# HGRN layer of a hybrid encoder step: turns, outputs and state updates of two time tiles placed between projection tiles

**Trace summary.** One profiled execution on the slowest core, in us unless ns is written; L12 is line 12 of the kernel. 1 busy time (PEld: TensorE's weight loads), 2 busy tenths in 40 slices (PEclk: granted clock), 3 DMA queues, 4 the chain that ended last, 5 costly groups with the idle time before them and its releaser, 6 DMA issues.

```text
span 1746.2 us, 26730 instructions
## 1 busy us (share of the span) xinstructions
PE 1251.7 (72%) x12028; PEld 830.0 (48%) x12028; DVE 455.1 (26%) x826; ACT 371.6 (21%) x756; POOL 64.2 (4%) x66
## 2 busy tenths in 40 slices
PE   6999987889856646656665799988485565664664
PEld 5777766764443323323332578774342332332332
DVE  3456444431331101101110248612511110110111
ACT  3244122123111111111111232523121111111112
POOL 0000003200000000000000001100000000000000
PEclk9999986669878888878888899987688888788888
DMA  6243010016859999999999141034789999999993
GB/s 254 97 143 113 1 37 4 3 62 253 356 214 421 420 420 421 420 421 421 420 422 394 53 145 49 1 121 151 329 346 420 419 420 421 421 420 420 422 420 146
DMA packets 72541, 473.23 MB, mean 271 GB/s; under 512 B 5601, under 2 KB 15073, under 8 KB 53601
## 3 DMA queue, kind: packets, MB, share of 16 engines
q1 hardware_dynamic: 70112, 466.68, 65.7%
q0 software_dynamic: 2304, 4.72, 0.8%
HBM read 468.28 MB, written 6.77 MB: 272 GB/s over the span
## 4 chain that ended last, share of the span: by engine, by line
PE 51%; DMA 30%; SPq 7%; DVE 5%; issue 5%; ACT 2%; DVEq 0%; ACTq 0%; POOLq 0%
DMA arena<-in_wu 25%; PE ps L1578 17%; PE ps L2022 8%; SPq L439 7%; PE ps L1965 5%; PE ps L2051 4%; DMA arena<-in_wg 4%; DVE arena L948 3%; PE ps L2041 2%; PE ps L2127 1%; DVE h L948 1%; PE ps L1907 1%; PE ps L1615 1%; PE ps L1974 1%; PE ps L1831 1%
## 5 line engine op out<-in xcount | busy, mean ns | idle before, releaser
L1578 PE MATMUL ps<-uT,arena 128*128 128x288 f32 x1216 | 309.1, 414 | 0.8 <-DVE uT L948 0.8
L2022 PE MATMUL ps<-arena,xn 128*32 128x256 f32 x2048 | 164.6, 491 | 156.9 <-issue 119.2
L1578 PEld LDWEIGHTS ps<-uT,arena 128*128 128x128 f32 x1216 | 234.0, 194 | 67.1 <-issue 2.2
L2022 PE MATMUL ps<-arena,uT 128*32 128x256 f32 x2048 | 163.8, 489 | 122.5 <-issue 85.9
L948 DVE TENSOR_TENSOR uT<-uT,ps 64x256 f32<-64x256 f32 (+1 forms) x72 | 30.2, 424 | 745.7 <-ACT uT L854 679.0
L2022 PEld LDWEIGHTS ps<-arena,xn 128*32 128x32 f32 x2048 | 90.9, 140 | 233.1 <-issue 218.4
L2022 PEld LDWEIGHTS ps<-arena,uT 128*32 128x32 f32 x2048 | 90.9, 139 | 196.1 <-issue 179.5
L2041 PE MATMUL ps<-arena,uT 128*32 128x256 f32 x2048 | 125.5, 385 | 21.3 <-issue 18.2
L863 ACT ACTIVATE xn<-ps 32x256 f32<-32x256 f32 x256 | 96.0, 375 | 199.3 <-PE ps L2041 106.9
L854 ACT ACTIVATE uT<-ps 64x256 f32<-64x256 f32 x64 | 24.1, 376 | 495.1 <-PE ps L2022 495.1
L2051 PE MATMUL ps<-xn,uT 128*128 128x512 f32 (+1 forms) x192 | 92.9, 609 | 18.9 <-DVE h L948 15.6
(11 more groups left out here) (340 smaller groups left out, 1154.4 us busy)
## 6 DMA issues: line engine op xcount, KB each, us to landing
arena<-in_wg SPq DMA_DIRECT2D x64, 2048.0 KB, 34.5
arena<-in_wu SPq DMA_DIRECT2D x64, 2048.0 KB, 31.0
arena<-in_wd SPq DMA_DIRECT2D x64, 2048.0 KB, 34.7
arena<-in_wA SPq DMA_DIRECT2D x11, 2048.0 KB, 8.2
arena<-in_wC SPq DMA_DIRECT2D x8, 2048.0 KB, 8.9
arena<-in_w_out_ab SPq DMA_DIRECT2D x4, 2048.0 KB, 7.7
arena<-in_w_out_c SPq DMA_DIRECT2D x2, 2048.0 KB, 11.7
xn_rows<-xn SPq DMA_DIRECT2D x4, 512.0 KB, 8.4
```

What stands on the lines that cost most here:

```text
L1578: m_ = MM(ps[:, banks[t % len(banks)], 0:TOK], ring[s][:, k, (t % 4) * P:(t % 4 + 1) * P], uT[:, k, :], start=(k == 0), stop=(k == KD - 1))
L2022: m_ = MM(ps[SLOTS * g:SLOTS * (g + 1), 2 + n % 2, 0:H2], x[:, k, SLOTS * q:SLOTS * (q + 1)], w[s][:, k, H2 * (g % 2):H2 * (g % 2 + 1)], s ...
```

**Timings so far.**

| what | value |
|---|---|
| median of 3 runs | 1747.25 us (1745.58 to 1747.4) |
| profiled execution, its own time | 1748.02 us |
| its span in the trace | 1746.2 us |
| TensorE matmul busy | 1251.7 us (72%) |
| VectorE, ScalarE, GpSimd busy | 455.1, 371.6, 64.2 us |
| chain that ended last: TensorE, DMA | 51%, 30% |
| granted TensorE clock, mean | 0.847 |
| HBM | 468.28 MB read, 272 GB/s over the span |

**Reference program.**

```python
def hgrn_mixer(u, s0, lb, w, j, block):
    q, fz, i, gz = split_cols(u @ w['w_in_c'][j], ...)
    q = jax.nn.silu(q)
    f = lb + (1.0 - lb) * jax.nn.sigmoid(fz)
    o, s_new = scan_blocks(hgrn_block, s0, (q, 1.0 - f, i, jnp.log(f)), block)
    o = rms_norm(o, w['hgrn_norm'][j]) * jax.nn.silu(gz)
    mix = o.reshape(bsz, l, -1) @ w['w_out_c'][j]
```

**Change tried.** The last 8 projection tiles (24 to 31, the output gate) now use banks 0 and 1 alone. Banks 2 and 3 serve the turns, outputs and gains of time tiles 0 and 1, of which one piece stands behind each of these 8 projection tiles. Keys and values of a time tile are transposed and copied one after the other, as two parts. Time tile 2 stays behind the projection, with its turns in banks 4 to 7, its output in banks 0 and 1 and its gain in banks 2 and 3. The first state update stands on VectorE between the masked products of time tiles 1 and 2, the other two behind them. The token rows of time tile 1 lie in the third ring slot, and the sample's state is loaded once projection tile 23 is done. The waits follow this order; SyncE's output-projection loads still wait for the last projection tile.

```diff
@@ -51,6 +51,8 @@
 
 AT_FORGET = HEADS + 3
 HG_STEPS = [(i, n) for i in range(TILES) for n in range(1 + sum(b < LEN[i] for b in LEVELS))]
+HG_TILE = 3 * HEADS
+HG_KEPT = [sum(1 for step in HG_STEPS if step[0] <= i) for i in range(TILES)]
 STEP_AT = [2 * HEADS + j * (2 * HEADS - 1) // (len(HG_STEPS) - 1) for j in range(len(HG_STEPS))]
 LAST_BANKS = [6, 2, 0]
 NOWHERE = 1.0e6
@@ -244,7 +246,7 @@
         hQ = [hQ0, xn_tile[1], take(cur, ARENA, 8, DEC_SEQ)]
         hK = [hK0, xn_tile[2], take(cur, ARENA, 8, DEC_SEQ)]
         hDec = [cvt_flat[:, 8 * (DEC_SEQ + q):8 * (DEC_SEQ + q + 1)] for q in range(TILES)]
-        tok_rows = [(hKt, hVt), (hE, hEq)]
+        tok_rows = [(hKt, hVt), (at(2 * KD * GROUP + 2048, 8, P), at(2 * KD * GROUP + 3072, 8, P))]
         hS = [at(2 * KD * GROUP, 8, P), at(2 * KD * GROUP + 1024, 8, P)]
         lbv = sb("lbv", [P, 6, HEADS])
 
@@ -486,8 +488,9 @@
             for g in range(3, C_GROUPS):
                 sp.wait_ge(S["proj_ps"], (AB_GROUPS + g - 2) * 4)
                 sp.dma_start(ring[g % 3].rearrange("p a b -> p (a b)"), ins["wC"][g]).then_inc(S[f"ring{g % 3}"], 16)
+            sp.wait_ge(S["proj_ps"], (AB_GROUPS + 6) * 4)
+            sp.dma_start(hS[1], ins["st_hgrn"].rearrange("h k v -> k h v")).then_inc(S["state_loaded"], 16)
             sp.wait_ge(S["proj_ps"], (AB_GROUPS + C_GROUPS) * 4)
-            sp.dma_start(hS[1], ins["st_hgrn"].rearrange("h k v -> k h v")).then_inc(S["state_loaded"], 16)
             for g in range(2):
                 load_rows(ring[g], ins["w_out_c"], g, S[f"out_loaded{g}"])
             for n, name in enumerate(("hgrn_p", "hgrn_s")):
@@ -890,17 +893,21 @@
                     nc.scalar.activation(hEq[:, :, 0:L], hEq[:, :, 0:L], ACT.Exp)
                     nc.scalar.activation(hDec[i], hg[:, :, c0 + L - 1], ACT.Exp).then_inc(S["hg_ex"], 1)
 
-            def hg_rows(i):
+            def hg_rows(i, part):
 
                 L = LEN[i]
-                kt, vt = tok_rows[i % 2]
-                act.wait_ge(S["hg_tr"], i + 1)
-                if i == 1:
-                    act.wait_ge(S["hg_in"], TILES)
-                elif i == 2:
-                    act.wait_ge(S["hg_y"], 1)
-                nc.scalar.activation(kt[0:L], bank(4, 8, P, n=2)[0:L], ACT.Copy)
-                nc.scalar.activation(vt[0:L], bank(6, 8, P, n=2)[0:L], ACT.Copy).then_inc(S["hg_acc"], 1)
+                act.wait_ge(S["hg_tr"], 2 * i + part + 1)
+                if i == 2:
+                    act.wait_ge(S["hg_y"], 2)
+                src = bank(4 + 2 * part if i == 2 else 2, 8, P, n=2)
+                nc.scalar.activation(tok_rows[i % 2][part][0:L], src[0:L], ACT.Copy).then_inc(S["hg_acc"], 1)
+
+            def hg_result(i):
+
+                L, c0 = LEN[i], AT[i]
+                act.wait_ge(S["hg_y"], 2 * i + 1)
+                src = bank(0 if i == 2 else 2, 8, P, n=2)
+                nc.scalar.activation(hcat[:, :, c0:c0 + L], src[:, :, 0:L], ACT.Copy).then_inc(S["hg_out"], 1)
 
             act.wait_ge(S["decay_in"], 1)
             nc.scalar.activation(lbv[:, 1:3, :], lbv[:, 1:3, :], ACT.Exp).then_inc(S["decay_act"], 1)
@@ -909,24 +916,23 @@
                 part, hd = t // HEADS, t % HEADS
                 dst = (hg, hq, hv, hz)[part]
                 fn = (ACT.Sigmoid, ACT.Silu, ACT.Copy, ACT.Silu)[part]
-                nc.scalar.activation(dst[:, hd, :], ps[:, t % 4, 0:TOK], fn).then_inc(S["proj_evac"], 1)
+                b = t % 4 if t < HG_TILE else t % 2
+                nc.scalar.activation(dst[:, hd, :], ps[:, b, 0:TOK], fn).then_inc(S["proj_evac"], 1)
                 if t == AT_FORGET:
                     act.wait_ge(S["decay_in"], 2)
                     nc.scalar.activation(hg, hg, ACT.Ln).then_inc(S["decay_act"], 1)
-
+                if t >= HG_TILE:
+                    i, part = divmod(t - HG_TILE, 4)
+                    if part < 2:
+                        hg_rows(i, part)
+                    elif part == 2:
+                        hg_result(i)
                 for (i, n), at_tile in zip(HG_STEPS, STEP_AT[:1] + STEP_AT):
                     if at_tile == t and n < sum(b < LEN[i] for b in LEVELS):
                         hg_exps(i, n)
-            for i in range(TILES):
-                L = LEN[i]
-                c0 = AT[i]
-                if i == 0:
-                    hg_rows(0)
-                if i + 1 < TILES:
-                    hg_rows(i + 1)
-                act.wait_ge(S["hg_y"], i + 1)
-                nc.scalar.activation(hcat[:, :, c0:c0 + L], bank(2, 8, P, n=2)[:, :, 0:L], ACT.Copy
-                                     ).then_inc(S["hg_out"], 1)
+            hg_rows(2, 0)
+            hg_rows(2, 1)
+            hg_result(2)
             act.wait_ge(S["hg_out"], TILES)
             head_roots(1, hcat, rs1)
             moe_act(1)
@@ -1480,6 +1486,16 @@
             v(tt(hg, hg, bc(lbv[:, 5, :].unsqueeze(2), HEADS, TOK), ALU.mult))
             v(tt(hg, hg, bc(lbv[:, 4, :].unsqueeze(2), HEADS, TOK), ALU.add))
             V.tensor_scalar(hk, hg, -1.0, 1.0, ALU.mult, ALU.add).then_inc(S["decay_in"], 1)
+            def hg_state(i):
+
+                st = hS[1 if i == 2 else 0]
+                dve.wait_ge(S["hg_y"], 2 * i + 2)
+                if i == 0:
+                    V.tensor_copy(st, bank(2, 8, P, n=2)).then_inc(S["hg_upd"], 1)
+                else:
+                    v(tt(st, st, bc(hDec[i].unsqueeze(2), 8, P), ALU.mult))
+                    tt(st, st, bank(2, 8, P, n=2), ALU.add).then_inc(S["hg_upd"], 1)
+
             dve.wait_ge(S["decay_act"], 2)
             for hd in range(HEADS):
                 v(V.tensor_tensor_scan(hg[:, hd, :], con[:, C_SCAN:C_SCAN + TOK], hg[:, hd, :], 0.0,
@@ -1532,16 +1548,10 @@
                     scaled(n)
                     keep(n)
                 keep(len(lv))
-            for i in range(TILES):
-                st = hS[1 if i == 2 else 0]
-                if i == 2:
-                    dve.wait_ge(S["state_loaded"], 32)
-                dve.wait_ge(S["hg_y"], i + 1)
-                if i == 0:
-                    V.tensor_copy(st, bank(0, 8, P, n=2)).then_inc(S["hg_upd"], 1)
-                else:
-                    v(tt(st, st, bc(hDec[i].unsqueeze(2), 8, P), ALU.mult))
-                    tt(st, st, bank(0, 8, P, n=2), ALU.add).then_inc(S["hg_upd"], 1)
+                if i == 1:
+                    hg_state(0)
+            hg_state(1)
+            hg_state(2)
             dve.wait_ge(S["hg_upd"], TILES)
             dve.wait_ge(S["hg_out"], TILES)
             head_norm(1, hcat, hz, rs1, vec[:, V_HNORM:V_HNORM + 1])
@@ -2127,44 +2137,72 @@
                     m_ = MM(bank(step_bank(m), 8, P, n=2)[0:L, hd, 0:L], a_, b_, start=True, stop=True)
                 m_.then_inc(S["hg_att"], 1)
 
-            def hg_turn(i):
-                L, c0 = LEN[i], AT[i]
-                pe.wait_ge(S["hg_in"], i + 1)
+            def hg_turn(i, part):
+
+                L, c0, b = LEN[i], AT[i], 4 + 2 * part if i == 2 else 2
+                if part == 0:
+                    pe.wait_ge(S["hg_in"], i + 1)
+                    if i == 0:
+                        pe.wait_ge(S["proj_evac"], CONV_TILES + Z_TILES + HG_TILE)
+                    elif i == 1:
+                        pe.wait_ge(S["hg_upd"], 1)
+                    else:
+                        pe.wait_ge(S["hg_keep"], len(HG_STEPS))
+                elif i < 2:
+                    pe.wait_ge(S["hg_acc"], 2 * i + 1)
                 for hd in range(8):
-                    nc.tensor.transpose(bank(4, 8, P, n=2)[0:L, hd, :], hK[i][:, hd, 0:L], ident)
-                    t_ = nc.tensor.transpose(bank(6, 8, P, n=2)[0:L, hd, :], hv[:, hd, c0:c0 + L], ident)
+                    src = hv[:, hd, c0:c0 + L] if part else hK[i][:, hd, 0:L]
+                    t_ = nc.tensor.transpose(bank(b, 8, P, n=2)[0:L, hd, :], src, ident)
                 t_.then_inc(S["hg_tr"], 1)
+
+            def hg_output(i):
+
+                L = LEN[i]
+                st, vt = hS[1 if i == 2 else 0], tok_rows[i % 2][1]
+                pe.wait_ge(S["hg_acc"], 2 * i + 2)
+                pe.wait_ge(S["hg_keep"], HG_KEPT[i])
+                if i == 1:
+                    pe.wait_ge(S["hg_upd"], 1)
+                elif i == 2:
+                    pe.wait_ge(S["state_loaded"], 32)
+                    pe.wait_ge(S["proj_evac"], CONV_TILES + Z_TILES + 4 * HEADS)
+                for hd in range(8):
+                    out = bank(0 if i == 2 else 2, 8, P, n=2)[:, hd, 0:L]
+                    m_ = MM(out, vt[0:L, hd, :], hA[i][0:L, hd, 0:L], start=True, stop=(i == 0))
+                    if i:
+                        m_ = MM(out, st[:, hd, :], hQ[i][:, hd, 0:L], start=False, stop=True)
+                m_.then_inc(S["hg_y"], 1)
+
+            def hg_gain(i):
+
+                L = LEN[i]
+                kt, vt = tok_rows[i % 2]
+                pe.wait_ge(S["hg_out"], min(i + 1, 2))
+                if i == 2:
```

(45 more changed lines are left out.)

**Estimate beforehand.** TensorE was taken to set the pace where the change acts. Of 36.3 us, less 11.2 moved, 2.5 stall and 12.9 left behind, 9.7 us are saved at full clock, about 8 with the clock risk: 1739.5 us, 1735 to 1745.

**Outcome.** The edit hardly moved the run time (-0.39%).

The kernel takes 1741.09 us (median of 20 runs, 1732.87 to 1748.95) against 1747.25 us before (20 runs, 1739.67 to 1752.68). The ratio is 0.9961, with a 95% interval of 0.9947 to 0.9975: faster by 0.39%, or 6.8 us (4.4 to 9.3). The profiled execution took 1744.96 us, with a span of 1743.1 us. The ratio is formed from the single runs of both kernels, so it can differ a little from the quotient of two medians.

What follows compares the result with a forecast made beforehand.

Steps and rivals of the forecast that it cites:

- the saving of about 8 us: Whole kernel: 9.7 us saved at full clock, 4 if the clock falls, the fall weighed at one in three.
- Work moved ahead of the last step of the masked products: Between the projection tiles: turns 0 and 1, outputs 0 and 1 and gain 0 take 11.2 us at full clock.
- The stall at projection tile 28: VectorE first waits for gain 0 and copies the state, about 6 us later against 4 slack: 2.5 us stall.
- The rest behind the last step: Gain 1, turn 2, rest of the copy, output 2, gain 2 and two update passes: 12.9 us stay there.
- The term of output 2: Behind the last step, output 2 was put at 3.6 us.
- The clock: Time tile 2: half clock followed a 2.6 us update wait; with only 1.4 us left, a fall was one in three.
- the fallback of 4 us: If the clock falls all the same at time tile 2, 5.5 us go back and 4 remain; one in three.
- the 9.7: From the last step to the head norm's first square: 9.7 us saved if the clock is full.
- The strongest way to slower: Gain 0 holds VectorE, TensorE stalls at tiles 28 to 31 at half clock: 16 us lost, about 1753; slower 0.04.

**Why the forecast held, and which of its terms were mis-sized.**

**Main cause.** The placement between the projection tiles makes the kernel faster. From the first level's exponential to the head norm it took 140.04 us before, 136.10 and 136.05 us in two traces after, and 144.51 us with the same code and all pieces behind the projection again. The 3.9 us gained against the kernel before are 2.0 us of TensorE waits (5.2 to 3.2) and 1.9 us of matmul time; 1.6 of that are turn 1 and output 0, which before stood partly in a 3.4 us stretch of half clock behind the 2.0 us wait for a copy. Against its own version with the pieces behind, the placement is worth 8.4 us; 4.5 of these only pay for what that version loses against the kernel before. Handling the pieces in two parts in one pair of banks accounts for most of this loss: its waits were 9.2 us against 5.2.

**The time.** 1739.5 us was forecast, in 1735 to 1745, and 1741.09 measured; the saving of about 8 us was 6.8 (4.4 to 9.3).

**Work moved ahead of the last step of the masked products: held.** The forecast put 11.2 us of turns, outputs and gains and 2.5 us of stall between the tiles, 13.7 in all. Counted from the same earlier step, that part grew by 12.9 us (46.63 to 59.55).

**The stall at projection tile 28: held.** It was said that VectorE would begin time tile 2 some 6 us later against TensorE, behind gain 0. It began 1.4 us behind the start of projection tile 27 before and 7.8 us behind it after, 6.4 us later; it sat 6.9 us idle, and TensorE waited 2.1 us against 2.5 forecast. With the copy of the state placed behind the first two level differences the wait was gone and the time from the first level's exponential to the head norm was 132.25 us in place of 136.10.

**The rest behind the last step: mis-sized.** For the last gains, turn, output and state update 12.9 us were forecast at full clock, and 19.4 measured. Two terms carry the 6.5 us. Output 2 was reckoned at 3.6 us, the length of output 1, and took 8.2; gain 2 was reckoned at 1.8 and took 3.72. The term of output 2 was wrong even at full clock: its 16 matmuls take 0.34 us each there and not 0.22, which makes 5.4 us. Each head has one matmul of 32 rows and one of 128, and with 128 rows in both they took 0.22 us, like those of output 1. The trace of before already had output 2 at 8.4 us; it was the longest piece of the stretch, and the forecast took a neighbour's length for it. The Trainium skill, page "TensorEngine Tiling (Array Packing)", section Key Properties, says that changing the tiling mode drains TensorE. If matmuls of 32 and of 128 rows run in two such modes, alternating them costs time at every change, and the measured 0.11 us more a matmul would fit; that it is a drain no run here shows.

**The clock: wrong odds and wrong reason.** It was said that the fall to half clock stood behind the 2.6 us wait for the update, and that with a shorter wait it would come in one case of three. It came in all eight traces (before, after twice, five variants), 1.0 to 3.8 us into output 2, also where TensorE had no pause ahead of it. So the fallback of 4 us for this stretch was the case that came true, not the 9.7. That it was met so closely, at 3.95, is two misses that offset each other: it put 18.4 us behind the last step where 19.4 were measured, and 13.7 ahead of it where it was 12.9. What makes the clock fall there isn't settled. Output 2, with 32 columns a matmul, is what TensorE was doing each time, and 128 rows in place of 32 didn't prevent it. The 3.4 us of half clock over turn 1 and output 0 did go away, which the forecast didn't count.

**Why the time came near all the same.** From the first level's exponential to the head norm 3.9 us were gained, half of the 8 forecast, and the timed interval of 4.4 to 9.3 us lies just above them (a second timing of the same kernel, with a ratio of 0.9965, 0.9945 to 0.9985, holds them). The forecast had no gain behind the head norm's first square, and there the traces show one: from it to the end 562.9 us before, 560.3 and 560.1 after. In the first 20 us of it the granted clock was 0.66 before and 0.82 in both traces after, and the first matmuls of the output projection took 10.4 us in place of 11.7; that is half of the 2.6 us. In the five other variants this part took 560.7 us where the clock there was 0.80, and 561.9 to 562.2 us where it was 0.67 or 0.68. Two of these slower four have the pieces between the projection tiles as the changed kernel has them, so the shorter half-clock stretch doesn't come from the placement alone; why it ended earlier in some traces stays open. The forecast's centre was near in part by this luck, which it had not reckoned with.

**The strongest way to slower** was a stall at each of tiles 28 to 31 and half clock over their matmuls. Only projection tile 28 stalled, for 2.1 us, and the granted clock was 1.00 from 1143 us, the end of that stall, to 1163 us, the end of the last step.

**What to carry to other kernels.**

Work placed between the tiles of a long matmul stage saves the waits around it, not its own length. Count the waits and the slow matmuls behind them, and take off what a narrower set of banks costs and each wait that the new order makes on another engine. For a piece that stays behind, use its own row of the trace and not that of a wider neighbour. Compare a stretch between two fixed events in both traces: this one repeated within 0.1 us, while whole executions of the changed kernel lay 16 us apart (1732.87 to 1748.95). A clock stretch that begins in the changed part can end behind it, so look at the granted clock there as well.

**What the runs showed of the hardware.**

- Where float32 matmuls of 32 and of 128 rows alternated, 32 columns wide, each took 0.34 us at full clock and 0.56 at half; with 128 rows in both each took 0.22 and 0.43 us.
- The granted clock went from 1.00 to 0.50 (2.4 to 1.2 GHz) 1.0 to 3.8 us into output 2 in all eight traces, whether TensorE had waited 2.6 us, 1.1 us or not at all ahead of it. The moment differed between variants: with the state copy later it fell 3.8 us in and not 1.4, and output 2 took 6.6 us in place of 8.2.
- A switch of ScalarE's function table cost 1.31 us from the end of one activation to the start of the next (1139.30 to 1140.61 us), of which the load itself is 1.28. The Trainium skill, page "ScalarE: Activation LUTs", section What ACT_TABLE_LOAD costs, has the same load of about 1283 ns but adds a drain of about 1380 ns, 2.66 us in all. No such drain shows in this trace, and here the measured 1.31 us decides.
